# Loads of x ahead of the stores of finished tiles, and a new order of the calls on every engine

**Profiler page.** The page is one execution under the profiler, slowest core; times in us unless marked ns, Lnnn a source line. Parts: engine busy times, 40 slices in busy tenths (PEclk is TensorE's granted clock), DMA queues, the critical chain, the costliest instruction groups (busy, mean ns, idle before and its releaser), DMA issues.

```text
span 946.3 us, 15888 instructions; the slowest of 8 cores (934.1 to 946.3 us)
## 1 busy us (share of the span) xinstructions
PE 805.3 (85%) x4918; PEld 458.2 (48%) x4918; DVE 576.0 (61%) x1011; ACT 529.6 (56%) x968; POOL 216.9 (23%) x288
## 2 busy tenths in 40 slices
PE   1478377867866887888999999999999999999995
PEld 1344133323423443555666664446777777764442
DVE  4457654784884678766888871115888888861111
ACT  2358726954983698865777751115666666642111
POOL 3200000001000102323555440012444444430010
PEclk9689689988989898988999999999999999999998
DMA  8980226015224522695777738223333333302233
GB/s 170 175 203 1 66 58 155 12 56 139 62 67 90 112 54 37 129 196 105 130 137 125 135 69 198 45 45 61 58 63 68 69 68 68 67 10 45 45 50 61
DMA packets 33330, 82.83 MB, mean 88 GB/s; under 512 B 13856, under 2 KB 14304, under 8 KB 32352
## 3 DMA queue, kind: packets, MB, share of 16 engines
q0 software_dynamic: 16656, 55.91, 36.3%
q1 hardware_dynamic: 16592, 25.91, 8.6%
HBM read 99.27 MB, written 20.62 MB: 127 GB/s over the span
## 4 chain that ended last, share of the span: by engine, by line
PE 66%; DMA 12%; ACT 7%; DVE 7%; issue 6%; SPq 0%; DVEq 0%; ACTq 0%; POOL 0%; POOLq 0%
PE ps L904 33%; PE ps L938 19%; DMA sb_xio<-x 8%; PE ps L557 4%; PE ps L637 4%; DMA sb_r<-w_in 2%; PE ps L908 2%; DMA h<-sb_hn2T 2%; PE ps L568 1%; DVE sb_arena L1425 1%; DVE sb_xio L1605 1%; DVE sb_arena L1571 1%; PE ps L899 1%; PE ps L548 1%; DVE sb_arena L1597 1%
## 5 line engine op out<-in xcount | busy, mean ns | idle before, releaser
L904 PE MATMUL ps<-sb_hn2T,sb_xio 128*128 128x343 bf16 (+1 forms) x2304 | 357.4, 313 | 8.3 <-DVE sb_hn2T L1443 4.3
L1891 DVE SCALAR_TENSOR_TENSOR sb_arena<-ps,sb_cst,sb_arena 128x341 f32<-128x341 f32 (+2 forms) x576 | 305.2, 589 | 61.2 <-ACT sb_arena L1347 60.8
L904 PEld LDWEIGHTS ps<-sb_hn2T,sb_xio 128*128 128x128 bf16 x2304 | 224.0, 99 | 120.4 <-issue 10.5
L1347 ACT ACTIVATE sb_arena<-ps,sb_cst 128x341 f32<-128x341 f32 (+2 forms) x288 | 187.3, 655 | 119.7 <-PE ps L904 47.1
L443 POOL TENSOR_TENSOR sb_arena<-sb_arena 128x342 bf16<-128x342 f32 x144 | 132.3, 919 | 231.9 <-ACT sb_arena L1328 164.0
L938 PE MATMUL ps<-sb_r,sb_arena 128*128 128x512 bf16 x816 | 176.4, 379 | 0.0
L938 PEld LDWEIGHTS ps<-sb_r,sb_arena 128*128 128x128 bf16 x816 | 79.8, 98 | 95.9
L1917 DVE SCALAR_TENSOR_TENSOR sb_bc<-ps,sb_smf,sb_bc 128x1024 f32<-128x1024 f32 x17 | 21.8, 1284 | 155.4 <-ACT sb_smf L1374 155.4
L557 PE MATMUL ps<-sb_arena,sb_r 128*128 128x512 bf16 (+1 forms) x480 | 101.7, 371 | 16.4 <-ACT sb_arena L979 6.9
L1369 ACT ACTIVATE sb_xio<-ps 128x1024 bf16<-128x1024 f32 x17 | 17.4, 1024 | 142.5 <-PE ps L938 142.5
L391 POOL DMA_DIRECT2D sb_xio<-x x17 | 14.9, 877 | 310.9 <-DVE sb_xio L1605 310.9
(11 more groups left out here) (124 smaller groups left out, 661.7 us busy)
## 6 DMA issues: line engine op xcount, KB each, us to landing
sb_xio<-w_up POOLq DMA_DIRECT2D x48, 512.0 KB, 6.2
sb_xio<-x SPq DMA_DIRECT2D x17, 512.0 KB, 5.3
sb_xio<-x POOLq DMA_DIRECT2D x17, 512.0 KB, 5.7
y<-sb_xio SPq DMA_DIRECT2D x17, 512.0 KB, 2.9
y<-sb_bc POOLq DMA_DIRECT2D x17, 512.0 KB, 5.4
sb_r<-w_down POOLq DMA_DIRECT2D x12, 512.0 KB, 6.4
sb_r<-w_in POOLq DMA_DIRECT2D x4, 1024.0 KB, 14.4
h<-sb_hn2T SPq DMA_DIRECT2D x9, 256.0 KB, 4.2
```

Of the source, the lines that this page charges most:

```text
L904: m = pe.matmul(bk[:, 0:n + 2], lhsT=wup[j % 3][:, kt, hb * 128:(hb + 1) * 128], rhs=hn2T[:, kt, t0:t0 + n + 2], start=(kt == 0), stop=(kt ...
L1347: act.activation(out=acc[:, 0:nq], in_=B[BANK[u] + i][:, 0:nq], func=AF.Identity, scale=C("wcf", 1, cc * 3), bias=C("bcf", 1, cc)).then_in ...
L1891: dve.scalar_tensor_tensor(out=acc[:, 0:nq], in0=bk[:, tap:tap + nq], scalar=C("wcf", 1, cc * 3 + tap), in1=acc[:, 0:nq], op0=ALU.mult, op ...
```

**Starting point.**

| | before |
|---|---|
| device time, median of 3 | 948.3 us |
| the profiled execution | 947.35 us |
| its span, slowest core (934.1 to 946.3 over the cores) | 946.3 us |
| TensorE busy | 805.3 us, 85% |
| VectorE busy | 576.0 us, 61% |
| ScalarE busy | 529.6 us, 56% |
| GpSimd busy | 216.9 us, 23% |
| DMA moved | 82.83 MB, mean 88 GB/s |

**Reference program.**

```python
def layer(x, ...):                       # one layer, D_MODEL 1024, D_FF 3072
    hn = rmsnorm(x, g_pre1)
    z = hn @ w_in                        # gate_a | xa | u | v, 512 columns each
    xa_c, new_conv = causal_dwconv(xa, conv_prev, w_conv_a, b_conv_a)
    h, h_last = rg_lru(xa_c, h0, w_r, b_r, w_i, b_i, lam, reset_first)
    ya = rmsnorm(h * jax.nn.gelu(gate_a), g_out_a)
    vn = layernorm(v, g_v, b_v)
    yb = rmsnorm(spatial_gate(u, vn, w_s, b_s), g_out_b)
    mix = jnp.concatenate([ya, yb], axis=-1) @ w_o
    x = x + rmsnorm(mix, g_post1)
    hn2 = rmsnorm(x, g_pre2)
    up = hn2 @ w_up
    upc, new_ffn = causal_dwconv(up, ffn_prev, w_conv_f, b_conv_f)
    f = (jax.nn.gelu(upc[..., :D_FF]) * upc[..., D_FF:]) @ w_down
    x = x + rmsnorm(f, g_post2)
```

**Modification.** SyncE's queue gets a written order: the loads of x stand several tiles earlier, before the stores of tiles that finish about then, and tile 1 is loaded before tile 0. GpSimd's queue issues the four pieces of w_in one after the other without waiting for tiles of x (the new `pool_hold` is not called), and the second half of w_o after `pool_vs`. The lists of TensorE, VectorE, ScalarE and GpSimd in the mixer stage, and `RING_SEQ` with them, hold the same calls in a new order; `NORM_SEQ` stays. Buffers, instructions and the channel mixer behind the lists stay as they are. The lists of calls are cut below to SyncE and GpSimd whole and the beginnings of the others.

```diff
--- before.py
+++ after.py
@@ -54,24 +54,24 @@
     (2, 10), (2, 11), (2, 12), (2, 13), (2, 14), (2, 15), (2, 16),
 ]
 RING_SEQ = [
-    ("c", 0, 0), ("c", 0, 1), ("c", 0, 2), ("c", 0, 3), ("v", 0, 0), ("s", 0, 0), ("x", 0, 0), ("x", 0, 1),
-    ("x", 0, 2), ("s", 0, 1), ("r", 0, 0), ("i", 0, 0), ("r", 0, 1), ("i", 0, 1), ("u", 0, 0), ("x", 0, 3),
-    ("s", 0, 2), ("u", 0, 1), ("s", 0, 3), ("u", 0, 2), ("u", 0, 3), ("g", 0, 0), ("g", 0, 1), ("x", 1, 0),
-    ("g", 0, 2), ("x", 1, 1), ("r", 0, 2), ("i", 0, 2), ("g", 0, 3), ("r", 0, 3), ("i", 0, 3), ("v", 1, 0),
-    ("v", 1, 1), ("v", 1, 2), ("v", 1, 3), ("x", 1, 2), ("x", 1, 3), ("s", 1, 0), ("s", 1, 1), ("u", 1, 0),
-    ("r", 1, 0), ("i", 1, 0), ("g", 1, 0), ("r", 1, 1), ("i", 1, 1), ("u", 1, 1), ("s", 1, 2), ("s", 1, 3),
-    ("u", 1, 2), ("u", 1, 3), ("g", 1, 1), ("g", 1, 2), ("g", 1, 3), ("r", 1, 2), ("i", 1, 2), ("r", 1, 3),
-    ("i", 1, 3), ("v", 2, 0), ("v", 2, 1), ("v", 2, 2), ("v", 2, 3), ("x", 2, 0), ("x", 2, 1), ("x", 2, 2),
...
@@ -289,34 +289,80 @@
         sp.dma_start(out=y_d[ROW[t], :, :], in_=xo[t % NXO]).then_inc(m_xs[t % NXO], 16)
 
     def sp_h2(t):
-        if t not in TILES[0]:
-            sp.wait_ge(v_hn2, t + 1)
-            sp.dma_start(out=h2_d[:, :, hcol(t) - 2:hcol(t) + 126], in_=stg[:, :, :]).then_inc(m_h2, 16)
-
-    def sp_program():
+        sp.wait_ge(v_hn2, t + 1)
+        sp.dma_start(out=h2_d[:, :, hcol(t) - 2:hcol(t) + 126], in_=stg[:, :, :]).then_inc(m_h2, 16)
+
+    def sp_gpre():
+        sp.dma_start(out=bc[:, 0:1024], in_=bc_d[:, 0:1024]).then_inc(m_gpre, 16)
+
+    def sp_cst():
+        sp.dma_start(out=cst[:], in_=cst_d[:, :]).then_inc(m_cst, 16)
+
+    def sp_gvb():
+        sp.dma_start(out=gvb[:, :], in_=bc_d[:, BC_GV:BC_GV + 512]).then_inc(m_gv, 16)
+        sp.dma_start(out=bvb[:, :], in_=bc_d[:, BC_BV:BC_BV + 512]).then_inc(m_gv, 16)
+
+    def sp_gains():
+
+        sp.wait_ge(m_win[3], 16)
+        sp.dma_start(out=bc[:, BC_GP1:KBS], in_=bc_d[:, BC_GP1:KBS]).then_inc(m_bc, 16)
+
+    def sp_vns():
+        sp.wait_ge(l_vs, 2)
+        sp.dma_start(out=vns_d[:, :], in_=vo).then_inc(m_vns, 16)
+
+    def sp_a():
+        sp_load(1)
         sp_load(0)
-        sp.dma_start(out=bc[:, 0:1024], in_=bc_d[:, 0:1024]).then_inc(m_gpre, 16)
-        sp_load(1)
-        sp.dma_start(out=cst[:], in_=cst_d[:, :]).then_inc(m_cst, 16)
+        sp_cst()
+        sp_gpre()
+        sp_load(4)
         sp_load(2)
         sp_load(3)
-        sp_load(4)
-        sp.dma_start(out=gvb[:, :], in_=bc_d[:, BC_GV:BC_GV + 512]).then_inc(m_gv, 16)
-        sp.dma_start(out=bvb[:, :], in_=bc_d[:, BC_BV:BC_BV + 512]).then_inc(m_gv, 16)
-
-        sp.wait_ge(m_win[3], 16)
-        sp.dma_start(out=bc[:, BC_GP1:KBS], in_=bc_d[:, BC_GP1:KBS]).then_inc(m_bc, 16)
+        sp_gvb()
+        sp_load(6)
         sp_load(5)
-        sp.wait_ge(l_vs, 2)
-        sp.dma_start(out=vns_d[:, :], in_=vo).then_inc(m_vns, 16)
-        sp_load(6)
-        for t in range(17):
-            sp_store(t)
-            if t > 0:
-                sp_h2(t - 1)
-            if t + 7 < 17:
-                sp_load(t + 7)
+        sp_gains()
+        sp_vns()
+        sp_load(8)
+        sp_load(7)
+        sp_load(9)
+        sp_load(10)
+        sp_load(11)
+        sp_store(1)
+        sp_store(0)
+        sp_store(4)
+        sp_load(13)
+        sp_load(12)
+        sp_store(2)
+        sp_store(3)
+        sp_load(14)
+        sp_load(16)
+        sp_h2(0)
+        sp_load(15)
+        sp_store(5)
+        sp_store(7)
+        sp_store(6)
+        sp_store(8)
+        sp_store(11)
+        sp_store(9)
+        sp_store(10)
+        sp_h2(9)
+        sp_store(12)
+        sp_h2(10)
+        sp_store(13)
+        sp_h2(11)
+        sp_h2(12)
+        sp_store(14)
+        sp_store(15)
+        sp_h2(13)
+        sp_h2(14)
+        sp_store(16)
+        sp_h2(15)
         sp_h2(16)
+
+    def sp_program():
+        sp_a()
 
         sp.wait_ge(v_xn, 34)
         sp.wait_ge(v_mn, 17)
@@ -344,8 +390,10 @@
         sp.wait_ge(m_ya[1], 16 * 8)
 
 
-    def pool_loads():
+    def pool_ident():
         pool.dma_start(out=identb[:], in_=ident_d[:, :]).then_inc(m_idb, 16)
+
+    def pool_ws():
         pool.wait_ge(v_zero, 3)
         pool.dma_start(out=wsP[0:64, :, :], in_=wst_d[0:64, :, :]).then_inc(m_ws, 16)
         pool.dma_start(out=wsP[64:128, :, 64:128], in_=wst_d[64:128, :, 64:128]).then_inc(m_ws, 16)
@@ -355,25 +403,22 @@
                            in_=bs_d[0:1, :, 0:64]).then_inc(m_ws, 16)
         pool.dma_start(out=rhs2P[1:2, :], in_=bs_d[0:1, :, :].rearrange("o h i -> o (h i)")).then_inc(m_ws, 16)
         pool.dma_start(out=lhs2[0:1, :], in_=bc_d[0:1, BC_BV:BC_BV + 512]).then_inc(m_ws, 16)
-        pool.wait_ge(m_x[1], 16)
-        pool_win(0)
+
+    def pool_wri():
         pool.wait_ge(v_zero, 5)
         for o in (0, 64):
             pool.dma_start(out=wr_bd[o:o + 64, :, o:o + 64], in_=wr_d[o:o + 64, :, :]).then_inc(m_wri, 16)
             pool.dma_start(out=wi_bd[o:o + 64, :, o:o + 64], in_=wi_d[o:o + 64, :, :]).then_inc(m_wri, 16)
-        pool.wait_ge(m_x[0], 32)
-        pool_win(1)
-        pool.wait_ge(m_x[1], 32)
-        pool_win(2)
-        pool_win(3)
-        pool_wo()
+
+    def pool_hold(t):
+
+        pool.wait_ge(m_x[t % NXI], 16 * (t // NXI + 1))
 
     def pool_win(k):
         pool.dma_start(out=win_sb[:, k, :, :], in_=win_d[:, k, :, :]).then_inc(m_win[k], 16)
 
-    def pool_wo():
-        for k2 in range(2):
-            pool.dma_start(out=wo_sb[:, 4 * k2:4 * k2 + 4, :], in_=wo_d[:, 4 * k2:4 * k2 + 4, :]).then_inc(m_wo[k2], 16)
+    def pool_wo(k2):
+        pool.dma_start(out=wo_sb[:, 4 * k2:4 * k2 + 4, :], in_=wo_d[:, 4 * k2:4 * k2 + 4, :]).then_inc(m_wo[k2], 16)
 
     def pool_vs():
 
@@ -465,36 +510,45 @@
             pool.dma_start(out=y_d[ROW[t], :, :], in_=t2[ci % 2][:, :], accum_op=ALU.add).then_inc(m_ya[ci % 2], 16)
 
     def pool_a():
+        pool_ws()
+        pool_ident()
+        pool_win(0)
+        pool_win(1)
+        pool_wri()
+        pool_win(2)
+        pool_win(3)
+        pool_wo(0)
         pool_vs()
+        pool_wo(1)
         pool_acc(0, 0)
         pool_acc(1, 0)
         pool_acc(1, 1)
+        pool_acc(1, 3)
         pool_acc(1, 2)
-        pool_acc(1, 3)
         pool_acc(2, 0)
         pool_acc(2, 1)
         pool_acc(2, 2)
         pool_acc(2, 3)
         pool_acc(3, 0)
+        pool_wup_first()
         pool_acc(3, 1)
         pool_acc(3, 2)
-        pool_wup_first()
         pool_acc(3, 3)
         pool_unit(0, 0, 0)
         pool_unit(0, 0, 1)
+        pool_acc(4, 0)
         pool_unit(0, 0, 2)
+        pool_acc(4, 1)
         pool_unit(0, 1, 0)
-        pool_acc(4, 0)
         pool_unit(0, 1, 1)
-        pool_acc(4, 1)
         pool_unit(0, 1, 2)
+        pool_acc(4, 2)
         pool_unit(0, 2, 0)
         pool_unit(0, 2, 1)
         pool_unit(0, 2, 2)
-        pool_acc(4, 2)
         pool_unit(0, 3, 0)
+        pool_unit(0, 3, 1)
         pool_acc(4, 3)
-        pool_unit(0, 3, 1)
         pool_unit(0, 3, 2)
         pool_unit(0, 4, 0)
         pool_unit(0, 4, 1)
@@ -504,7 +558,6 @@
         pool_unit(0, 5, 2)
 
     def pool_program():
-        pool_loads()
         pool_a()
         for h in range(2):
             pool_b(h)
...
@@ -662,199 +715,199 @@
         pe_norm(1, 1)
         pe_c2()
         pe_v(0, 0)
-        pe_s(0, 0)
-        pe_norm(1, 2)
         pe_xa(0, 0)
         pe_xa(0, 1)
+        pe_ri(0, 0)
+        pe_ri(0, 1)
+        pe_norm(1, 2)
+        pe_s(0, 0)
+        pe_s(0, 1)
         pe_xa(0, 2)
-        pe_s(0, 1)
-        pe_ri(0, 0)
+        pe_u(0, 0)
+        pe_s(0, 2)
+        pe_u(0, 1)
+        pe_u(0, 2)
+        pe_xa(0, 3)
         pe_norm(1, 3)
-        pe_ri(0, 1)
-        pe_u(0, 0)
-        pe_xa(0, 3)
-        pe_s(0, 2)
         pe_norm(1, 4)
-        pe_u(0, 1)
-        pe_s(0, 3)
-        pe_u(0, 2)
-        pe_u(0, 3)
         pe_g(0, 0)
         pe_g(0, 1)
         pe_xa(1, 0)
+        pe_s(0, 3)
         pe_g(0, 2)
         pe_xa(1, 1)
+        pe_u(0, 3)
+        pe_g(0, 3)
+        pe_ri(0, 2)
+        pe_ri(0, 3)
+        pe_xa(1, 2)
+        pe_v(1, 0)
         pe_ss(0, 1)
-        pe_ri(0, 2)
-        pe_g(0, 3)
-        pe_ri(0, 3)
-        pe_v(1, 0)
         pe_v(1, 1)
         pe_v(1, 2)
         pe_v(1, 3)
-        pe_xa(1, 2)
         pe_xa(1, 3)
+        pe_ss(0, 0)
         pe_s(1, 0)
+        pe_ri(1, 0)
+        pe_ri(1, 1)
+        pe_norm(1, 5)
         pe_s(1, 1)
+        pe_wo(0, 0)
+        pe_s(1, 2)
         pe_u(1, 0)
-        pe_ss(0, 0)
-        pe_ri(1, 0)
+        pe_u(1, 1)
+        pe_s(1, 3)
         pe_g(1, 0)
-        pe_norm(1, 5)
-        pe_ri(1, 1)
-        pe_wo(0, 0)
-        pe_u(1, 1)
-        pe_s(1, 2)
-        pe_s(1, 3)
         pe_u(1, 2)
-        pe_u(1, 3)
...
@@ -1089,187 +1142,186 @@
     def act_a():
         act_sq1(0, 0)
         act_sq1(1, 0)
+        act_lam()
         act_r1(0, 0)
         act_r1(1, 0)
```

(338 more changed lines are left out.)

158 lines of the change are left out of this document (74 added, 84 removed), and 28 rows, old and new, of the table RING_SEQ.

**Outcome.** Change in run time: -4.0%.

| | before | after |
|---|---|---|
| ratio of the times, 95% interval | 1 | 0.9598 [0.9551, 0.9644] |
| the profiled execution, us | 947.35 | 906.31 |
| its span, us (slowest core) | 946.3 | 905.2 |
| TensorE, VectorE, ScalarE busy, us | 805.3, 576.0, 529.6 | 790.6, 576.4, 533.4 |

What follows compares the result with a forecast made beforehand. The mixer stage was taken as bound by no single engine, all waiting together on loads held behind stores. 948.3 us less 21 for early loads and 3 for the start gave about 924 us, 8 in 10 between 906 and 944.

Steps and rivals of the forecast that it cites:

- worth nothing by itself: Mixer stage, the other four engines' lists: their new order only follows the earlier tiles and counts 0 us.
- three pairs on the chain of waits: Mixer stage: addition of x, then a held load, three times, 34.8 us; all leave the chain, about 60%, 21 us, gained.
- the stores that go later: SyncE's queue in the mixer stage: stores moved behind loads free buffers needed only some operations later; no cost counted.
- The start: Start of the kernel: pieces of w_in no longer wait for tiles of x; 3 us gained.
- the threat that the prediction named: Start: w_in and w_o crowd tiles 0 to 4, first blocks 23 us later, 962 us; slower by over 2%: 0.07.
- Nothing behind the mixer stage gave the time back: Behind the mixer stage, TensorE nine tenths busy or more and unedited: the mixer stage's gain or loss reaches the end whole.

**Why the prediction had the direction and missed the cause.**

**The main cause.** The new order of the calls, which the early loads allow, brought the larger part of the gain. With loads early, stores in their old order and the calls in their old order the kernel took 0.991 of the time before; with the new calls, their own order of loads and stores and the old start it took 0.967. That difference is 2.4%, about 22 of the 38 us. The early loads under the old calls gave 0.9%, the new start under the new calls 0.7%, and the three make up the 4.0%.

How the order of the calls does it: the mixer stage is a pipeline of blocks of four tiles. The xa projection is the first call on TensorE that needs all four tiles of a block loaded, normalized, transposed and copied. From its start to the block's first finished tile (VectorE's normed product of the w_o call) it took block 2 59.2 to 62.0 us in eight of nine kernels, and 74.9 us only where the new calls had to wait for late loads; blocks 3 and 4 took 59.1 to 60.3 us before and after. So what changed is when that projection starts.

In the old lists the tiles of block 2 stood between the three w_o calls of block 1, one by one; the xa projection began 23 us after the first finished tile of block 1 (154.1 against 131.0 us). In the new lists two tiles are transposed right behind the first w_o call, and it begins 7 us after (128.9 against 122.1 us). Put on top of the kernel with early loads and old calls, this one handover in the new manner brought 937.5 down to 929.3 us; turned back to the old manner in the new kernel, it gave 920.5 us, 1.1% above the kernel after. That is 8 to 10 of the 38 us, shown from both sides.

The rest of what the new order of calls gives, about 1.3% or 12 us (0.980 with early loads and one new handover, 0.967 for the new kernel with the old start), wasn't taken apart, nor was the new order of the PSUM banks, which goes with the calls; the one handover left that order as it was. The lead in the traces grows by 14 us between the first finished tiles of blocks 3 and 4, where each of the last two transposes moved ahead of a w_o call and the xa projection begins 8.5 instead of 22.2 us after the first finished tile of block 3, but no run tried that one alone.

A part of the gain may also be TensorE's clock: its mean granted clock between 80 and 320 us rose from 0.88 to 0.94. Before, the granted clock fell to 0.50 after TensorE had been busy for 4.2 of 10 us, waiting among others for the last tile of block 2, and a v projection took 3.37 us instead of 1.89. The shorter waits and the higher clock came together, and no run separates them.

**The step that failed: the new order of the calls "worth nothing by itself".** The prediction took the order of the calls as something that follows the earlier tiles, and put it at nothing in its sum. It is the other way round: the earlier tiles are what allows the order, and the order is what pays. With the new load order alone the kernel took 943.9 us, a ratio of 0.999. With the new calls and the loads put back behind the stores it took 975.4 us, 1.033, and ScalarE waited 68.4 us for tiles of x between 80 and 390 us where it had waited 19.6 us before. Both together, with the new start, give 0.960. An engine that works through a list in order uses an early tile only if the call that takes it stands early: with the loads early and the lists old, tile 8 was squared at 140.1 us instead of 145.6; in the new kernel it was squared at 113.1 us. The Trainium skill, on the page "TensorE: Matmul & The Clock Gate", in the section "Architectural detail: the array is 16× 32×32, not 1× 128×128", calls the queues of ScalarE and VectorE strictly first in, first out. The trace agrees: with the loads put back, ScalarE stood still for 13.6 us until a tile had landed at 196 us, and then ran the next four instructions after that tile's square without a gap, so there was other work behind the wait.

**The gain of the early loads was mis-sized.** The prediction summed three pairs on the chain of waits, each the DMA that adds x to a finished tile and the load of a later tile behind it, 34.8 us, and took 60%, 21 us. The rows did vanish from the chain, but measured by themselves, with the stores kept in time, the early loads gave 0.9%, 8.8 us. ScalarE, which takes the tiles, had stood still for them 19.6 us in all, and in the trace of the kernel with early loads and old calls the lead was 5.3 us at the first finished tile of block 2 and 6.3 us at that of block 4, so the second and third pair gave about 1 us there. What most likely took their place is the old order of the calls itself, the next tiles' transposes and projections between the w_o calls; that is argued, and no run isolates it.

**The stores were not harmless.** The prediction said that the stores that go later free buffers needed only some operations later. With the old lists that was wrong at once: the store of tile 0 went at 146 us instead of 107, and ScalarE waited 12.6 us for it. With the stores in their old order, and the loads only one to three stores earlier than before, the kernel was 0.8% faster (937.5 us, 0.991, against 0.999).

**The start was worth 6.7 us where 3 us were forecast, and only with the new lists.** With the old start the new kernel was at 0.967 instead of 0.960. With the old lists the new start cost 0.8%, and ScalarE then waited 23.7 us for tile 3 of x: its load went 9 us later, behind another load that waited for its buffer, and took 20.7 us to land instead of about 11. The slower landing fits the threat that the prediction named, w_in crowding out the first tiles; the later start is the order of the loads of x. The start was changed as a whole (the identity and the second half of w_o moved too), so what w_in without holds costs or gives by itself stays open. What is shown is that the new order of the calls turns the loss into a gain.

**What held.** Nothing behind the mixer stage gave the time back: on the two traced cores TensorE's unbroken piece of the first-half channel mixer begins 43 us earlier (389.1 against 432.5 us) and ends 41 us earlier (520.7 against 561.5 us), and the span is 41 us shorter. The forecast of 924 us was near only because two errors partly cancel: 21 us for the early loads where 9 were measured, and nothing for the order of the calls where about 22 were.

**What to carry to other kernels.**

A DMA on the chain of waits shows when its consumer ran, not what would run earlier without it: before you count it as gain, look at how long the engine that takes the tile stood still for it (19.6 us here, against 34.8 us on the chain), where that call stands in the list of its engine, and what stands ahead of it. In a pipeline of blocks, find the one call that needs all of the next block's inputs, measure from it to the block's first output, and if that distance is the same in several traces, look for the gain in how early this call can start. When a queue served in order gets loads moved forward, check the stores that fall behind them: a load waiting for its buffer holds the store that another buffer is waiting for.
